# RWKV-7 chunk scores as 64-row matmuls, and the running inverse transposed on VectorE

**Profiler page.** The page is one execution under the profiler, slowest core; times in us unless marked ns, Lnnn a source line. Parts: engine busy times, 40 slices in busy tenths (PEclk is TensorE's granted clock), DMA queues, the critical chain, the costliest instruction groups (busy, mean ns, idle before and its releaser), DMA issues.

```text
span 900.0 us, 11694 instructions
## 1 busy us (share of the span) xinstructions
PE 764.5 (85%) x4606; PEld 547.9 (61%) x4606; DVE 351.3 (39%) x627; ACT 296.4 (33%) x519; POOL 163.9 (18%) x197
## 2 busy tenths in 40 slices
PE   2999999998899899899899958899877887880794
PEld 2877778865686786778744545455544544440683
DVE  3433445375555655664411461111111111117564
ACT  6422234175654646544402301111000000013264
POOL 3000102242622414305000011111212111105000
PEclk9999999999999999999999968999989898896798
DMA  8222412110000000002292453879999999985001
GB/s 277 81 93 92 141 47 94 36 36 2 1 1 1 1 2 1 1 1 94 99 376 99 182 210 115 352 300 420 420 421 420 421 421 421 418 333 205 1 24 70
DMA packets 39900, 151.37 MB, mean 168 GB/s; under 512 B 5296, under 2 KB 19248, under 8 KB 27184
## 3 DMA queue, kind: packets, MB, share of 16 engines
q1 hardware_dynamic: 35248, 142.36, 40.4%
q0 software_dynamic: 4608, 8.40, 2.5%
HBM read 146.54 MB, written 12.58 MB: 177 GB/s over the span
## 4 chain that ended last, share of the span: by engine, by line
PE 58%; DMA 18%; DVE 12%; ACT 7%; issue 4%; SPq 1%; POOL 0%; ACTq 0%; DVEq 0%; POOLq 0%
DMA arena<-w_in 15%; PE psum L1458 10%; PE psum L1707 9%; PE psum L1611 6%; PE psum L1768 5%; PE psum L1561 3%; PE psum L1454 3%; PE psum L1570 2%; PE psum L1686 2%; PE psum L1724 2%; PE psum L1641 2%; ACT parts L845 1%; DVE arena L1360 1%; DMA arena<-w_in_in 1%; PE psum L1517 1%
## 5 line engine op out<-in xcount | busy, mean ns | idle before, releaser
L1707 PE MATMUL psum<-arena 128*64 128x256 f32 x1024 | 126.3, 409 | 28.4 <-DMA arena<-w_in 27.5
L1707 PEld LDWEIGHTS psum<-arena 128*64 128x64 f32 x1024 | 83.3, 148 | 77.1 <-issue 43.4
L1458 PE MATMUL psum<-parts 128*128 128x512 f32 x528 | 124.7, 395 | 4.4 <-DVE parts L1111 3.0
L1458 PEld LDWEIGHTS psum<-parts 128*128 128x128 f32 x528 | 98.6, 188 | 29.5 <-issue 9.3
L1314 DVE TENSOR_TENSOR arena<-psum,arena 128x256 f32<-128x256 f32 x16 | 6.8, 425 | 167.0 <-ACT arena L971 167.0
L720 POOL TENSOR_TENSOR arena<-arena 128x512 f32<-128x512 f32 x40 | 54.9, 1374 | 93.3 <-issue 69.6
L1724 PE MATMUL psum<-arena 128*64 128x512 f32 x256 | 58.5, 598 | 8.7 <-ACT arena L973 8.7
L971 ACT ACTIVATE arena<-psum 128x256 f32<-128x256 f32 x16 | 6.2, 385 | 166.8 <-PE psum L1707 166.8
L1611 PE MATMUL psum<-arena 128*128 128x512 f32 x128 | 56.5, 593 | 2.4 <-DMA arena<-w_out_in 2.4
L761 POOL DMA_INDIRECT y_rows<-arena x16 | 16.2, 1013 | 215.7 <-DVE arena L1319 215.7
L1106 DVE TENSOR_TENSOR parts<-arena,parts 128x2048 fp32r<-128x2048 f32 x13 | 30.0, 2310 | 58.9 <-ACT parts L845 58.8
(11 more groups left out here) (268 smaller groups left out, 1207.8 us busy)
## 6 DMA issues: line engine op xcount, KB each, us to landing
arena<-w_in SPq DMA_DIRECT2D x64, 1024.0 KB, 15.4
arena<-w2e_in SPq DMA_DIRECT2D x32, 1024.0 KB, 18.7
arena<-w_in_in SPq DMA_DIRECT2D x13, 1024.0 KB, 5.6
arena<-w_out_in SPq DMA_DIRECT2D x2, 2048.0 KB, 7.9
arena<-gate_w_in SPq DMA_DIRECT2D x1, 4096.0 KB, 17.8
arena<-y_rows SPq DMA_DIRECT2D x8, 512.0 KB, 7.2
arena<-x_in SPq DMA_DIRECT2D x4, 512.0 KB, 5.3
arena<-bias_in SPq DMA_DIRECT2D x8, 256.0 KB, 2.7
```

The source lines that it names most:

```text
L1458: ins = pe.matmul(zb, w[:, n % 2, k, c:c + P], h[:, k, :], start=first, stop=last)
L1707: ins = pe.matmul(bank(2 + s)[64 * e:64 * e + 64, w * DE:(w + 1) * DE], x_slot_t[s][:, k, 64 * e:64 * e + 64], (w1_sb, w3_sb)[w][s][:, e, ...
```

**Timings so far.**

| what | value |
|---|---|
| median time, 3 runs | 900.44 us |
| span of the profiled execution | 900.0 us |
| TensorE busy, whole span | 764.5 us (85%), 4606 matmul instructions |
| VectorE busy | 351.3 us (39%) |
| ScalarE busy | 296.4 us (33%) |
| GpSimd busy | 163.9 us (18%) |
| fourth pair: from its first score product to its first level product | 395.45 to 408.49 us |
| fourth pair: start of one level to the start of the next | 413.49 to 418.68 us |
| third pair: from its first score product to its first level product | 334.32 to 347.36 us |
| third pair: its five levels | 347.36 to 384.82 us |
| 352 to 395 us | TensorE busy 38.56 of 43, VectorE 26.22, ScalarE 25.93, GpSimd 13.05 |
| 395 to 412 us | TensorE busy 16.27 of 17, VectorE 9.85, ScalarE 7.91, GpSimd 7.42 |

**Computes.**

```python
def step(state, inp):
    r_t, w_t, k_t, v_t, a_t, b_t = inp
    sa = jnp.einsum('bhij,bhj->bhi', state, a_t)
    state = (state * w_t[:, :, None, :] + sa[..., None] * b_t[:, :, None, :]
             + v_t[..., None] * k_t[:, :, None, :])
    y_t = jnp.einsum('bhij,bhj->bhi', state, r_t)
    return state, y_t
...
_, ys = lax.scan(step, s0, xs)      # over the 512 tokens, for each head
```

**Modification.** The zero-padded copies of the decayed rows (`ar_head`, made on GpSimd) are gone. The decayed a and r rows are written straight into `ar_dec`, and each score product of 128 rows and 512 columns becomes two of 64 rows and 256 columns, one for each head, the two sides of a head in one PSUM bank; the masks now go by head instead of by side, and wait for the products of both sides. The transposes of the running inverse on TensorE and their copies on ScalarE are gone: VectorE transposes the 32x32 blocks of the four matrices with one instruction after the start and after each of levels 1 to 4, where no block is larger than 32x32. Buffers are placed anew. The diff, cut to its core:

```diff
@@ buffers
-        r_dec = [grid(178, T), grid(158, T)]
-        ar_head = grid(160, NT, 4 * P)
-        a_dec = grid(168, T)
+        ar_dec = [grid(160, NT, 2, P), grid(176, NT, 2, P)]
...
@@ gpsimd, slot
-                if k == NSLOT - 1:
-                    pool.wait_ge(unit_in_used, prep)
...
-                            copy(ar_head[rows, :, (2 * h + x) * P:(2 * h + x + 1) * P],
-                                 src[rows, :].rearrange("p (n t) -> p n t", t=P)).then_inc(ar_ready, 1)
...
@@ scalar
-                for s in range(2):
-                    if s == 1:
-                        act.wait_ge(g_mm, p + 1)
-                        act.activation(rhs[:, :, :, HD:P], bank(6).rearrange("p (n h d) -> p n h d", n=NT, h=2), ACT.Copy).then_inc(ga_ready, 1)
-                    act.wait_ge(tr_mm, 2 * LV * p + s + 1)
-                    act.activation(mats(t_inv)(s), bank(4 + s).rearrange("p (m t) -> p m t", t=P), ACT.Copy).then_inc(tt_ready, 1)
+                act.wait_ge(g_mm, p + 1)
+                act.activation(rhs[:, :, :, HD:P], bank(6).rearrange("p (n h d) -> p n h d", n=NT, h=2), ACT.Copy).then_inc(ga_ready, 1)
                 for l in range(1, LV + 1):
                     m = LV * p + l - 1
                     for s in range(2):
-                        if l >= 2:
-                            act.wait_ge(tr_mm, 2 * m + s + 1)
-                            act.activation(mats(t_inv_t)(s), bank(4 + s).rearrange("p (m t) -> p m t", t=P), ACT.Copy).then_inc(tt_ready, 1)
                         act.wait_ge(x_mm, 2 * m + s + 1)
...
@@ vector
                 for t in range(NT):
-                    dve.wait_ge(s1_mm, NT * p + t + 1)
-                    dve.tensor_tensor(within[:, t, :].rearrange("p (h n) -> p h n", h=2), bank(6).rearrange("p (h n) -> p h n", h=2), mask_2h, ALU.mult).then_inc(within_ready, 1)
-                    dve.wait_ge(s2_mm, NT * p + t + 1)
-                    dve.tensor_tensor(across[:, t, :].rearrange("p (h n) -> p h n", h=2), bank(7).rearrange("p (h n) -> p h n", h=2), mask_2h, ALU.mult).then_inc(across_ready, 1)
+                    for h in range(2):
+                        dve.wait_ge(score_mm[h], NT * p + t + 1)
+                        dve.tensor_tensor(chunk_scores[:, t, h].rearrange("p k x t -> p k (x t)"), bank(6 + h).rearrange("p (k n) -> p k n", k=2), mask_2h, ALU.mult).then_inc(score_ready[h], 1)
...
                     dve.tensor_tensor(heads4(mats(t_inv_t)(s)), heads4(mats(t_inv_t)(s)), over(ident), ALU.add).then_inc(tt_init, 1)
+                    dve.wait_ge(tt_init, 2 * p + s + 1)
+                    dve.transpose(flat(mats(t_inv)(s)), flat(mats(t_inv_t)(s))).then_inc(tt_ready, 1)
                 for l in range(1, LV + 1):
...
                         dve.tensor_tensor(dst, bank(2 + s).rearrange("p (m t) -> p m t", t=P), dst, ALU.add).then_inc(t_ready, 1)
+                        if l < LV:
+                            dve.wait_ge(t_ready, 2 * m + s + 1)
+                            dve.transpose(flat(mats(t_inv_t)(s)), flat(mats(t_inv)(s))).then_inc(tt_ready, 1)
                         slot(2 * (l - 1) + s, p - 1 if p else None, p + 1 if p + 1 < NP else None)
...
@@ tensor
-                pe.wait_ge(ar_ready, 4 * (p + 1))
...
-                    if t:
-                        pe.wait_ge(within_ready, NT * p + t)
-                    pe.matmul(bank(6), b_inc[:, tok], ar_head[:, t, :], start=True, stop=True).then_inc(s1_mm, 1)
-                    if t:
-                        pe.wait_ge(across_ready, NT * p + t)
-                    pe.matmul(bank(7), k_inc[:, tok], ar_head[:, t, :], start=True, stop=True).then_inc(s2_mm, 1)
+                    for kind, src in enumerate((b_inc, k_inc)):
+                        for h in range(2):
+                            if t and kind == 0:
+                                pe.wait_ge(score_ready[h], NT * p + t)
+                            rows = slice(64 * h, 64 * h + 64)
+                            ins = pe.matmul(bank(6 + h)[:, kind * 2 * P:(kind + 1) * 2 * P], src[rows, tok], ar_dec[p % 2][rows, t].rearrange("p x t -> p (x t)"), start=True, stop=True)
+                            if kind == 1:
+                                ins.then_inc(score_mm[h], 1)
...
-                    pe.wait_ge(tok_ready, NT * p + 3 + s)
-                    pe.wait_ge(tt_init, 2 * p + s + 1)
-                    for m in range(4):
-                        ins = pe.transpose(bank(4 + s)[:, m * P:(m + 1) * P], t_inv_t[:, 4 * s + m, :], ident)
-                    ins.then_inc(tr_mm, 1)
...
                         if l >= 2:
                             pe.wait_ge(t_ready, 2 * (m - 1) + s + 1)
-                            for n in range(4):
-                                ins = pe.transpose(bank(4 + s)[:, n * P:(n + 1) * P], t_inv[:, 4 * s + n, :], ident)
-                            ins.then_inc(tr_mm, 1)
```

More of the change, by code:

```diff
@@ L90, in grid @@
                 n *= d
-            names = "abcd"[:len(dims)]
+            names = "abcde"[:len(dims)]
             spec = "p (" + " ".join(names) + ") -> p " + " ".join(names)
@@ L129, in hybrid_trunk @@
         shift_buf = [grid(204, 520)[:, 0:T + 1], grid(192, 520)[:, 0:T + 1]]
-        within = grid(88, NT, 4 * P)
-        across = grid(96, NT, 4 * P)
+        chunk_scores = grid(88, NT, 2, 2, 2, P)
         m_level = [grid(104, 8, P), grid(108, 8, P)]
@@ L156, in hybrid_trunk @@
         b_end = grid(174, T)
-        k_end = grid(176, T)
+        k_end = grid(164, T)
         sgw = grid(180, T)
@@ L400, in hybrid_trunk @@
         g_ready = sem("g_ready")
-        ar_ready = sem("ar_ready")
         unit_in_used = sem("unit_in_used")
[L404 to L407, removed]
+        score_mm = [sem("score_mm0"), sem("score_mm1")]
+        score_ready = [sem("score_ready0"), sem("score_ready1")]
         tok_mm = sem("tok_mm")
@@ L415, in hybrid_trunk @@
         t_ready = sem("t_ready")
-        tr_mm = sem("tr_mm")
         tt_ready = sem("tt_ready")
@@ L522, in mats, with score, flat, tiled @@
             return lambda s: m[:, 4 * s:4 * s + 4, :]
+        def score(t, h, kind, x):
+            return chunk_scores[:, t, h, kind, x, :]
+        B_SIDE, K_SIDE, A_ROW, R_ROW = 0, 1, 0, 1
         def n_of(s):
-            return within.rearrange("p n (h x t) -> p n h x t", h=2, x=2)[:, 2 * s:2 * s + 2, :, 0, :]
+            return chunk_scores[:, 2 * s:2 * s + 2, :, B_SIDE, A_ROW, :]
+        def flat(ap):
+            return ap.rearrange("p m t -> p (m t)")
+        def tiled(ap):
+            return ap.rearrange("p (n t) -> p n t", n=NT)
         def heads4(ap):
@@ L672, in slot @@
                     pool.wait_ge(cum_split, 2 * prep + 2)
-                if k == NSLOT - 1:
-                    pool.wait_ge(unit_in_used, prep)
[L675 to L679, removed]
-                            copy(ar_head[rows, :, (2 * h + x) * P:(2 * h + x + 1) * P],
-                                 src[rows, :].rearrange("p (n t) -> p n t", t=P)).then_inc(ar_ready, 1)
-                            pool.wait_ge(ar_ready, 4 * prep + 2 * x + h + 1)
-            pool.wait_ge(xn_ready, NT)
-            chain(pool.memset(ar_head, 0.0))
             for k in range(NSLOT):
@@ L713, in _ @@
             for p in range(NP):
-                pool.wait_ge(within_ready, NT * (p + 1))
+                for h in range(2):
+                    pool.wait_ge(score_ready[h], NT * (p + 1))
                 for l in range(1, LV + 1):
@@ L1084, in slot @@
                         dve.tensor_copy(d_end[q % 2], dec[:, C - 1::C])
-                        dve.tensor_tensor(r_dec[q % 2], r, dec, ALU.mult).then_inc(rt_ready, 1)
+                        dve.tensor_tensor(ar_dec[q % 2][:, :, R_ROW, :], tiled(r), tiled(dec), ALU.mult).then_inc(rt_ready, 1)
                         dve.wait_ge(prep_mm, 5 * q + 4)
@@ L1091, in slot @@
                         dve.wait_ge(unit_in_used, q)
-                        dve.wait_ge(ar_ready, 4 * q)
                         dve.wait_ge(decay_ready, 4 * q + 2)
-                        dve.scalar_tensor_tensor(out=a_dec, in0=kkn, scalar=-1.0, in1=cum_x, op0=ALU.mult, op1=ALU.mult).then_inc(at_ready, 1)
+                        dve.scalar_tensor_tensor(out=ar_dec[q % 2][:, :, A_ROW, :], in0=tiled(kkn), scalar=-1.0, in1=tiled(cum_x), op0=ALU.mult, op1=ALU.mult).then_inc(at_ready, 1)
                         chain(dve.tensor_tensor(knorm, kkn, iclr, ALU.mult))
@@ L1169, in _ @@
                     s = t // 2
-                    dve.wait_ge(within_ready, NT * p + t + 1)
+                    for h in range(2):
+                        dve.wait_ge(score_ready[h], NT * p + t + 1)
                     chain(dve.tensor_tensor(heads4(mats(t_inv_t)(s)), n_of(s), over(level_mask(0)), ALU.mult))
                     dve.tensor_tensor(heads4(mats(t_inv_t)(s)), heads4(mats(t_inv_t)(s)), over(ident), ALU.add).then_inc(tt_init, 1)
+                    dve.wait_ge(tt_init, 2 * p + s + 1)
```

(40 more changed lines are left out.)

**Effect.** Change in run time: +2.3%.

The changed kernel takes 922.12 us (median of 4 runs, 914.79 to 925.37) against 899.86 us (median of 4, one more than in the table ahead of the change): a ratio of 1.0228, 95% interval 1.019 to 1.0266. It is slower by 22 us, or 2.3%. The profiled execution has a span of 922.9 us against 900.0. Each profile shows one execution of its kernel; the kernel before, taken again beside the experiments, spread from 896.2 to 905.4 us.

What follows compares the result with a forecast made beforehand. The prediction took TensorE as nearly always busy in the four pairs, with VectorE close behind in the same loop. Levels gaining 4 us and scores giving back 2 us made 2 us less: 898 us, range 887 to 909.

Steps and rivals of the forecast that it cites:

- 4 us less in the levels, 2 us more in the scores, so 2 us less: Four pairs: levels gain 1 us a pair, 4 in all; scores give back 2; the end follows, 898 us.
- the opposite case: VectorE transposes take twice the estimate, longer waits lower TensorE's clock some microseconds each time: 910 us; slower by over 1%: 0.18.
- A VectorE transpose of 128x512 costs 0.65 us, up to 1.6 beside GpSimd: Ten transposes added to VectorE, 0.65 us each by adds of that size, up to 1.6 us beside GpSimd.
- the feared case: A VectorE transpose beside GpSimd takes up to 1.6 us, as an operation from SBUF to SBUF does there.
- A level gains 0.3 us: Fourth pair's levels: TensorE saves 0.86 us, its wait for the scan's add grows about 0.6, gaining 0.3 us a level.
- In pairs that prepare the next one, VectorE decides, and the gain is as small: Levels of those pairs: VectorE decides when the second half may start; counted 1 us gained a pair.
- The scores give back 0.5 us a pair: Scores: masks wait for both sides, VectorE has two more transposes, second half starts 0.5 us later; 2 us over four pairs.
- Together 2 us less: Four pairs, levels and scores together: 2 us less, and the kernel's end follows one to one, 898 us.
- GpSimd's dropped copies were waited for by nobody: GpSimd's copies for the scores: nothing waited for them; no gain was counted for dropping them.

**Why the prediction was wrong.**

The forecast was 898 us, no change within 1%; the kernel took 922 us, 2.3% more.

**The main cause of the outcome is TensorE's clock.** With ten groups of transposes a pair gone, and the score products lighter, TensorE waits longer for VectorE and has less to do between the waits, and the chip grants it half speed (0.50) for several microseconds: in the third pair from 356.25 to 366.5 us, behind a wait of 1.13 us for the masks of the scores, and from 380.1 to 387.0 us, from inside a wait of 3.37 us on. In the first of these stretches the 16 records of the last product group of the scores took 3.67 us instead of 2.00. The four pairs have nine such falls instead of two. Length times missing clock, summed over the four pairs, went from 3.8 to 29.4 us; the four pairs grew by 19.8 us, from 232.1 to 251.9. The proof is a kernel with all of the change and unread TensorE transposes put into the waits: 900.38 us (ratio to before 1.0002, 0.9981 to 1.0023), the clock at 0.99 to 1.00 through all four pairs, which took 229.8 us. More work on TensorE made it 22 us faster.

**The step that failed** is the sum "4 us less in the levels, 2 us more in the scores, so 2 us less": it added instruction times and waits at one speed and put the clock at nothing, where its term grew by 25.6 us (3.8 to 29.4, an estimate on the high side; filling the waits gave 22.1 us back). The clock came in only as an aside of the opposite case, "some microseconds each time", tied to VectorE transposes of twice the assumed length and priced at 910 us in all. The transposes weren't twice as long (0.71 us against 0.65), and the clock fell all the same. The trace of before had the warning: in the third pair's third level, TensorE waited 2.38 us for VectorE, and the products behind the wait took 1.83 and 1.92 us instead of 1.06; the granted clock was 0.51 from 364.5 to 368 us. A change that lengthens this wait, and opens new ones, had to be priced with the clock.

Point by point:

- *A VectorE transpose of 128x512 costs 0.65 us, up to 1.6 beside GpSimd.* Measured 0.71 us on average over all 40 (the add that the figure was taken from stands in its row with 0.69). One at 359.55 us, with GpSimd at work and right behind an operation of 1.64 us, still took 0.71. Nearly right in size, and the feared case did not come.
- *A level gains 0.3 us: 0.86 us of transposes saved, 0.6 of wait added, since the VectorE transpose stands ahead of the add that TensorE waits for.* The path was right, the gain was smaller. In a level of the fourth pair at full clock the wait grew by the whole transpose, 0.72 us, and the level went from 5.19 to 5.10 us.
- *In pairs that prepare the next one, VectorE decides, and the gain is as small.* Right as a mechanism: the wait in level 3 of the third pair went from 2.38 to 3.37 us. Its price was not: the products behind it then took 2.08 and 1.92 us at half speed.
- *The scores give back 0.5 us a pair.* Right at full clock: the fourth pair, which kept its clock (0.99), went from 13.04 to 13.63 us. With the 64-row scores alone a pair's scores took 12.91 us, so against those the loss is 0.72 us, the length of one VectorE transpose, which stands ahead of the third tile's masks. The other three pairs lost their clock (0.76 to 0.81) and took 15.5 to 16.3 us.
- *Together 2 us less.* At the clock granted the four pairs took 19.8 us more. Whether it holds at full clock stays open: the changed kernel's pairs would take between 222.5 us (length less the clock term) and 229.8 us (the kernel with filled waits), those of the kernel before between 228.3 and 232.1.
- *GpSimd's dropped copies were waited for by nobody.* With the 64-row scores alone, copies gone, the kernel took 898.62 us (ratio 0.9992, 0.9962 to 1.0021): no measurable gain in the median. One profile of it had the wait in level 3 of pairs 2 and 3 at 1.27 us instead of 2.38 and no fall of the clock there, 6.3 us less in the four pairs; that the dropped copies did this is not shown.

The two parts of the change don't simply add up. The 64-row scores alone cost nothing, and their profile keeps a clock of 1.00; the VectorE transposes alone cost 1.6% (ratio 1.0162, 1.0116 to 1.0209), most of their clock term in the levels; both together cost 2.3%. The ratios alone would hardly carry this, but the score stages do: 51.7 us and 55.3 us with one part each, 61.1 us with both. There the transpose on VectorE lengthens the wait for the masks ahead of the fourth tile from 0.41 to 1.13 us, and the lighter score products leave TensorE less to do around it. Putting the old TensorE transposes back unread, around the stage's last product group, left the fall in pairs 1 and 4, since it comes ahead of them; doing the operand transposes of the second and third tile three times over as well, ahead of the waits for the masks, kept the clock at 1.00 in all four pairs (54.6 us).

More TensorE work is no cure as such. The old transposes done unread at their old places, in the levels behind the waits, gave 925.53 us (ratio 1.0291): they raised the clock in part and cost their own time where TensorE sets the pace.

The Trainium skill, page "TensorE: Matmul & The Clock Gate", section "What's actually happening", says that the slow clock is the default and that activity releases it. The trace agrees: the granted clock was 0.50 from 380.1 us on, inside a wait, and 1.00 again at 387.0, some 6 us after the work set in again. The same page's section "HAM oscillation — how this bites in real kernels" tells of a kernel that pays the slow start anew in every tile because of the waits between the tiles. The levels do the like here, with VectorE in the place of the DMA, though not in every level: the third pair's levels have falls at 380.1 and 397.2 us only.

What stays open: some 3 us of the difference lie outside the pairs (1.8 ahead, 1.3 behind). Ahead of the pairs the clock also dips in the profiles (0.96 from 20 to 60 us in the changed kernel, 0.92 from 200 to 218 us with the VectorE transposes alone, 0.91 there with the filled waits), in code that no experiment was aimed at. With one profile of each kernel it can't be told whether the change has a part in that. How long a wait must be to make the clock fall, and how far it must be filled, was not taken apart.

**What to carry to other kernels.**

Where TensorE is the busy engine, read its granted clock by stage before taking work from it, and look at what the products behind each wait cost: if one wait in the trace already halves the speed of what follows, a change that thins TensorE's work or lengthens its waits can pay the clock on top, and the sum at full speed is only the best case. Work put into the waits brought the clock back here; shortening the waits of the changed kernel was not tried. When a change with two parts loses time, run each part alone: here one part was harmless by itself and, by the score stages, made the other's loss larger.

**What the runs showed of the hardware.**

- Unread transposes hold TensorE's clock up as well as read ones, when they stand in the waits: 232 records more, and 922 us became 900 us.
- The clock fell behind a wait of only 1.13 us in a thinly filled stage (0.50 from 356.25 us, third pair of the changed kernel). The same 64-row scores with TensorE's transposes, where that wait is 0.41 us, kept 1.00.
- Little decides it: with the old transposes put back unread, pairs 2 and 3 held 1.00 in their scores, and pairs 1 and 4, with the same instructions and the same wait of 1.13 us, fell to 0.81 and 0.80. In the changed kernel itself pair 4 has that wait too and kept its clock up to the last 0.2 us of its scores.
- Two products on the two halves of the rows run side by side, where nothing keeps them apart. The eight records of the first tile's 64-row scores (256 columns each) take 1.07 us from the first to what follows (279.50 to 280.57 us); the four 512-column records of the padded form, as many columns in all, take 1.72 us (334.32 to 336.04). In the fourth tile, where each head's products wait for its own mask, the eight take 1.65 us (354.42 to 356.07). The Trainium skill, page "TensorE: Matmul & The Clock Gate", section "Part 3: Packing small matmuls — row/col tiling", has such tiles overlap; the trace agrees.
- VectorE's transpose of 128x512 float32 in 32x32 blocks takes 0.71 us, about as long as the 0.69 us add beside it.
